# Eight more modulation blocks of layer 2 summed on VectorE, and a square moved to ScalarE

### What is the reference?

```python
def modulation(cvec, w_mod, b_mod):
    m = (jax.nn.silu(cvec) @ w_mod + b_mod)[..., None, :]
    return jnp.split(m, MOD_CHUNKS, axis=-1)

def layer(x, cvec, p, ctx):
    sh1, sc1, g1, sh2, sc2, g2 = modulation(cvec, p['w_mod'], p['b_mod'])
    h = rmsnorm(x, p['norm1_g']) * (1.0 + sc1) + sh1
    mix, ctx_tensors = token_mixers(h, p, ctx)
    x = x + g1 * mix
    h = rmsnorm(x, p['norm2_g']) * (1.0 + sc2) + sh2
    x = x + g2 * (jnp.square(jax.nn.relu(h @ p['w_mlp1'])) @ p['w_mlp2'])
    return x, ctx_tensors
```

### What was edited?

Blocks 8 to 15 of `mod1`, which went to TensorE directly, are summed on VectorE too, ahead of the twelve of `mod2`: 20 blocks in place of 12. Sums now also follow the second and fourth pair of `w_mlp1` units in a quarter. The one-hot products come four units after the last block of each four. The rows of `mod1` are read and put to use later, since they are complete later. The fp32 square of the relu'd rows, in both layers, is made by ScalarE ahead of its rounded square, in place of VectorE.

```diff
@@ -78,12 +78,13 @@
 FIRST_MOD2 = {("pool", 1): range(0, 4), ("xbc", 5): range(4, 8), ("xbc", 9): range(8, 12), ("pool", 3): range(12, 16),
               ("fill", 13): range(16, 20), ("fill", 17): range(20, 24), ("fill", 22): range(24, 28),
               ("fill", 27): range(28, 32)}
-NEXT_MOD = {6 * n + 5: range(MOD_GAP + 4 * n, MOD_GAP + 4 * n + 4) for n in range(4)}
-SUM_BLOCKS = 12
+NEXT_MOD = {5: [("mod1", i) for i in range(4, 8)], 39: [("mod2", i) for i in range(12, 16)]}
+SUM_LIST = [("mod1", i) for i in range(8, 16)] + [("mod2", i) for i in range(12)]
+SUM_BLOCKS = len(SUM_LIST)
 SUM_PLACES = 3
-SUM_AFTER = {1: range(SUM_PLACES)}
-SUM_AFTER.update({16 * ((p - 3) // 4) + 2 * ((p - 3) % 4) + 17: range(p, p + 1) for p in range(SUM_PLACES, SUM_BLOCKS)})
-HOT_AFTER = {16 * n + 19: n for n in range(SUM_BLOCKS // 4)}
+SUM_STEPS = [16 * q + j for q in range(4) for j in (3, 7, 9, 11, 13, 15)][0:SUM_BLOCKS]
+SUM_AFTER = {SUM_STEPS[p] + 4 if p else 1: p for p in range(SUM_BLOCKS)}
+HOT_AFTER = {SUM_STEPS[4 * m + 3] + 4: m for m in range(SUM_BLOCKS // 4)}
 
 
 def unit_order():
@@ -105,10 +106,9 @@
         for n, u in enumerate(fill[1:], 1):
             out += [u] + [(0, "mod2", m) for m in FIRST_MOD2.get(("fill", n), ()) if l == 0]
         out += run(l, "z", 8) + run(l, "gsb", 2, 2) + run(l, "so", 8) + run(l, "wo", 8)
-        mods = run(l + 1, "mod1", 16) + run(l + 1, "mod2", 4, SUM_BLOCKS) if l + 1 < DEPTH else []
-        out += mods[0:MOD_GAP]
+        out += run(l + 1, "mod1", MOD_GAP) if l + 1 < DEPTH else []
         for i in range(64):
-            out += run(l, "mlp", 1, i) + [mods[n] for n in NEXT_MOD.get(i, ()) if mods]
+            out += run(l, "mlp", 1, i) + [(l + 1,) + u for u in NEXT_MOD.get(i, ()) if l + 1 < DEPTH]
     return out
 
 
@@ -691,27 +691,28 @@
                     for b in range(4):
                         for kh in range(2):
                             tall(l, name, 2 * b + kh, w, l * D + kh * 512, b * 256)
-                later = []
-                if l + 1 < DEPTH:
+                later = l + 1 < DEPTH
+                if later:
                     columns_in(l + 1)
                     params_in(l + 1)
-                    later = [("mod1", i) for i in range(16)] + [("mod2", i) for i in range(SUM_BLOCKS, 32 - MOD_START - LATE)]
-                    for name, i in later[0:MOD_GAP]:
-                        mod(l + 1, name, i)
+                    for i in range(MOD_GAP):
+                        mod(l + 1, "mod1", i)
                 for j in range(64):
                     q, b, kh = j // 16, (j % 8) // 2, j % 2
                     if j % 16 < 8:
                         tall(l, "mlp", j, w_m1_r, l * D + kh * 512, q * 1024 + b * 256)
                     else:
                         tall(l, "mlp", j, w_m2_r, l * DFF + q * 1024 + kh * 512, b * 256)
-                    for n in NEXT_MOD.get(j, ()) if later else ():
-                        mod(l + 1, *later[n])
-                    for p in SUM_AFTER.get(j, ()) if later else ():
+                    for name, i in NEXT_MOD.get(j, ()) if later else ():
+                        mod(l + 1, name, i)
+                    if later and j in SUM_AFTER:
+                        p = SUM_AFTER[j]
+                        name, i = SUM_LIST[p]
                         if p == 0:
                             sp.wait_ge(m_ready, (l + 1) * KT)
                         if p >= SUM_PLACES:
                             sp.wait_ge(block_summed, p - SUM_PLACES + 1)
-                        k0, c0 = (l + 1) * D + (p % 4) * 256, (p // 4 + 4) * 512
+                        k0, c0 = (l + 1) * D + (i % 4) * 256, (i // 4 + (4 if name == "mod2" else 0)) * 512
                         sp.dma_start(sum_w[p % SUM_PLACES].rearrange("p (k n) -> p k n", k=2),
                                      w_mod_r[k0:k0 + 256, c0:c0 + 512].rearrange("(k p) n -> p k n", p=P))\
                             .then_inc(sum_loaded[p % SUM_PLACES], 16)
@@ -823,14 +824,17 @@
                                                stop=i >= (14 if name == "mod1" else 30), skip_group_check=True)
                     return ins
 
-                def sum_products(n):
-
-                    dst = seg_ps[:, 1, :]
-                    pe.wait_ge(block_summed, 4 * n + 4)
+                def sum_products(m):
+
+                    name, i = SUM_LIST[4 * m]
+                    n = i // 4
+                    first = (name, i) == ("mod2", 0)
+                    dst = seg_ps[:, name == "mod2", :]
+                    pe.wait_ge(block_summed, 4 * m + 4)
                     for q in range(4):
-                        v, cols = (q % 2, slice(256 * (q // 2), 256 * (q // 2) + 256)) if n else (q % 2, slice(0, 512))
-                        row = hot[:, 31 - 4 * n - v:63 - 4 * n - v] if n or q < 2 else c4[:, 30:62]
-                        ins = nc.tensor.matmul(dst[32 * q:32 * q + 32, cols], row, mod_sum[:, v, cols], start=n == 0, stop=False,
+                        v, cols = (q % 2, slice(0, 512) if first else slice(256 * (q // 2), 256 * (q // 2) + 256))
+                        row = c4[:, 30:62] if first and q >= 2 else hot[:, 31 - 4 * n - v:63 - 4 * n - v]
+                        ins = nc.tensor.matmul(dst[32 * q:32 * q + 32, cols], row, mod_sum[:, v, cols], start=first, stop=False,
                                                skip_group_check=True)
                     ins.then_inc(sum_read, 1)
 
@@ -1175,11 +1179,9 @@
                         if b == 0:
                             pe.wait_ge(m_ready, l * KT + 4 * kh + 4)
                         gemm_cm("wo", 2 * b + kh, bhi, blo, 4 * kh, kh == 0, kh == 1)
-                later = []
                 if l + 1 < DEPTH:
-                    later = [("mod1", i) for i in range(16)] + [("mod2", i) for i in range(SUM_BLOCKS, 32 - MOD_START - LATE)]
-                    for name, i in later[0:MOD_GAP]:
-                        gemm_mod(l + 1, name, i)
+                    for i in range(MOD_GAP):
+                        gemm_mod(l + 1, "mod1", i)
                 def out_transposes(k_range):
                     for k in k_range:
                         pe.wait_ge(x_mlp, DEPTH * 4 * KT + k + 1)
@@ -1203,13 +1205,13 @@
                             if j < 10:
                                 pe.wait_ge(hid_ready, (l * 4 + q) * KT + 4 * kh + 4)
                             gemm_cm("mlp", 16 * q + j, bhi, blo, 4 * kh, kh == 0, kh == 1)
-                        for n in NEXT_MOD.get(16 * q + j, ()) if later else ():
-                            gemm_mod(l + 1, *later[n])
+                        for name, i in NEXT_MOD.get(16 * q + j, ()) if l + 1 < DEPTH else ():
+                            gemm_mod(l + 1, name, i)
                         if l + 1 < DEPTH and 16 * q + j in HOT_AFTER:
                             sum_products(HOT_AFTER[16 * q + j])
                         if l + 1 < DEPTH and (q, j) == (0, 3):
                             row_transposes(l + 1)
-                        if l + 1 < DEPTH and (q, j) == (1, 9):
+                        if l + 1 < DEPTH and (q, j) == (2, 1):
                             mod_columns(l + 1, 0)
                         if l + 1 < DEPTH and (q, j) == (3, 15):
                             stats(l + 1, 0, (SUMMED[l + 1, 0] - 1,))
@@ -1282,8 +1284,10 @@
 
                 def mod_rows(of, part):
                     name = ("mod1", "mod2")[part]
-                    if of * 2 + part:
-                        done(name, (15, 31)[part], of=of)
+                    if of and part == 0:
+                        act.wait_ge(sum_read, 2)
+                    elif part:
+                        done(name, 31, of=of)
                     else:
                         act.wait_ge(mods_done, 1)
                     if of == 0 and part == 1:
@@ -1627,24 +1631,23 @@
 
                 for q in range(4):
                     for b in range(4):
-                        if l + 1 < DEPTH and (q, b) == (1, 3):
-                            mod_rows(l + 1, 0)
                         ahead("mlp", 16 * q + 2 * b + 1)
                         for m in range(2):
                             k = 2 * b + m
                             n = (l * 4 + q) * KT + k
                             act.wait_ge(scaled_ready, n + 1)
-                            if n >= 2:
-                                act.wait_ge(hid_sq, n - 1)
                             row = tb[:, 2 + k % 2, 0:T]
                             for v, (c, d) in enumerate(SEG):
                                 ins = nc.scalar.activation(row[:, c:d], tb[:, k % 2, c:d], ACT.Relu, bias=hbias[:, k % 2, v:v + 1])
                             ins.then_inc(relu_ready, 1)
                             act.wait_ge(relu_ready, n + 1)
+                            nc.scalar.activation(tb[:, k % 2, 0:T], row, ACT.Square).then_inc(hid_sq, 1)
                             nc.scalar.activation(bhi[k][:, :], row, ACT.Square).then_inc(hid_hi, 1)
```

(11 more changed lines are left out.)

### What does the profiler show before the change?

One profiled execution on the slowest core, in us unless ns is written; L12 is line 12 of the kernel. 1 busy time (PEld: TensorE's weight loads), 2 busy tenths in 40 slices (PEclk: granted clock), 3 DMA queues, 4 the chain that ended last, 5 costly groups with the idle time before them and its releaser, 6 DMA issues.

```text
span 1435.5 us, 20909 instructions
## 1 busy us (share of the span) xinstructions
PE 1407.6 (98%) x8209; PEld 1304.4 (91%) x8209; DVE 915.8 (64%) x1515; ACT 672.5 (47%) x1252; POOL 113.9 (8%) x102
## 2 busy tenths in 40 slices
PE   6999999899999999999999999999999999999998
PEld 3988888788899998999989998889989999999998
DVE  6677564675566676767666876667746675555562
ACT  4746545343635425252536565553435453434252
POOL 0000102320001000000010011041300010000000
PEclk9999999999999999999999999999999999999999
DMA  9665427575346667755336442355443434343431
GB/s 362 189 220 172 128 74 235 183 227 154 110 131 211 219 235 241 256 162 159 121 80 189 123 111 67 102 161 162 147 132 105 131 118 129 121 127 123 126 125 44
DMA packets 191193, 222.97 MB, mean 155 GB/s; under 512 B 11263, under 2 KB 156791, under 8 KB 191095
## 3 DMA queue, kind: packets, MB, share of 16 engines
q1 hardware_dynamic: 191094, 221.64, 48.8%
HBM read 217.58 MB, written 4.03 MB: 154 GB/s over the span
## 4 chain that ended last, share of the span: by engine, by line
PE 91%; DMA 3%; DVE 3%; ACT 1%; issue 1%; SPq 0%; POOL 0%; ACTq 0%; DVEq 0%
PE bank L778 24%; PE bank L779 24%; PE bank L780 24%; PE bank L798 2%; PE bank L799 2%; PE bank L800 2%; PE bank L822 1%; PE seg_ps L986 1%; PE y_ps L1075 1%; PE y_ps L1012 1%; PE y_ps L1106 1%; DMA back_rows<-acs_rows 1%; PE y_ps L1002 1%; DMA dts<-in_w_mod_dram 1%; DMA ahead_rows<-acs_rows 1%
## 5 line engine op out<-in xcount | busy, mean ns | idle before, releaser
L1690 DVE TENSOR_TENSOR wlo<-raw,whi 128x1024 fp32r<-128x1024 f32 (+1 forms) x288 | 351.8, 1229 | 208.7 <-ACT whi L1242 207.0
L778 PE MATMUL bank<-ahi,whi 128*128 128x384 f32 (+1 forms) x1280 | 443.3, 346 | 0.9 <-DVE wlo L1690 0.9
L1242 ACT CAST whi<-raw 128x1024 fp32r<-128x1024 f32 (+1 forms) x288 | 296.0, 1035 | 303.9 <-PE bank L780 207.5
L780 PE MATMUL bank<-ahi,wlo 128*128 128x384 f32 (+1 forms) x1280 | 432.9, 338 | 0.0
L779 PE MATMUL bank<-alo,whi 128*128 128x384 f32 (+1 forms) x1280 | 432.8, 338 | 0.0
L778 PE MATMUL bank<-bhi,whi 128*128 128x384 f32 x768 | 264.2, 344 | 0.5 <-DVE tb L1982 0.5
L779 PE MATMUL bank<-blo,whi 128*128 128x384 f32 x768 | 259.4, 338 | 0.0
L780 PE MATMUL bank<-bhi,wlo 128*128 128x384 f32 x768 | 259.3, 338 | 0.0
L778 PEld LDWEIGHTS bank<-ahi,whi 128*128 128x128 f32 x1280 | 241.3, 189 | 11.3 <-issue 8.3
L779 PEld LDWEIGHTS bank<-alo,whi 128*128 128x128 f32 x1280 | 241.4, 189 | 3.5 <-issue 2.9
L780 PEld LDWEIGHTS bank<-ahi,wlo 128*128 128x128 f32 x1280 | 241.1, 188 | 0.0
(11 more groups left out here) (280 smaller groups left out, 1431.4 us busy)
## 6 DMA issues: line engine op xcount, KB each, us to landing
raw<-in_w_mlp_dram SPq DMA_DIRECT2D x128, 512.0 KB, 3.6
raw<-in_w_in_dram SPq DMA_DIRECT2D x104, 512.0 KB, 4.0
raw<-in_w_mod_dram SPq DMA_DIRECT2D x64, 512.0 KB, 5.9
raw<-in_w_ssd_o_dram SPq DMA_DIRECT2D x16, 512.0 KB, 3.5
raw<-in_w_out_dram SPq DMA_DIRECT2D x16, 512.0 KB, 3.5
arena_g<-in_w_mod_dram SPq DMA_DIRECT2D x13, 512.0 KB, 4.5
arena_s<-in_w_mod_dram SPq DMA_DIRECT2D x12, 512.0 KB, 6.5
ahead_rows<-acs_rows SPq DMA_DIRECT2D x12, 512.0 KB, 5.3
```

Source lines behind the costliest of these rows:

```text
L778: nc.tensor.matmul(dst, uh[:, k, tm_cols(m)], hi[k0 + k], start=first and k == 0, stop=False)
L780: ins = nc.tensor.matmul(dst, ul[:, k, tm_cols(m)], hi[k0 + k], start=False, stop=last and k == 3)
L1242: nc.scalar.copy(dst, src).then_inc(hi_ready, 1)
L1690: nc.vector.tensor_tensor(rest, full, top.bitcast(F32), ALU.subtract).then_inc(lo_ready, 1)
```

### How long did it take before?

| | |
|---|---|
| median of 3 runs | 1440.29 us (1439.53 to 1440.70) |
| the profiled execution, its own time | 1437.26 us |
| its span | 1435.5 us |
| PE (TensorE matmul) busy | 1407.6 us, 98% |
| DVE (VectorE) busy | 915.8 us, 64% |
| ACT (ScalarE) busy | 672.5 us, 47% |
| POOL (GpSimd) busy | 113.9 us, 8% |
| granted clock of TensorE | 0.997 of full speed |
| mean DMA rate | 155 GB/s |

### What was expected?

TensorE was taken to bound layer 1's feed-forward stage; 2 x (1.85 - 0.57) = 2.56 us saved, with nothing from VectorE's sums or ScalarE's square reaching TensorE, gave 1437.8 us, range 1436.4 to 1439.7.

### Faster or slower?

About level: a run takes 0.46% more time than it did.

The changed kernel takes 1446.08 us in the median of seven runs (1441.54 to 1449.85), against 1440.05 us for the kernel before, run beside it (seven runs, 1435.64 to 1440.70). The ratio is 1.0046 with a 95% interval of 1.0028 to 1.0064. Run again later, it took 1447.47 us in eight runs against 1441.11 us in nineteen: 1.0040, interval 1.0025 to 1.0055. The change makes the kernel about 6 us slower.

The account below looks back on a forecast made before the run.

Parts of the forecast that it names:

- the strongest way to the other side: Layer 1 feed-forward: three summed blocks wait on VectorE for their buffer; with the longer square chain, about 1444 us; slower: 0.08.
- That single check: After the buffer wait, VectorE's sum, weight-tile split and hand-overs take about 4.6 us, against some 5 us until TensorE needs that tile.
- 1.3 us of room becomes about 0.8: Last low half of the squared rows: ScalarE's square adds about 0.5 us to its chain; nothing should reach TensorE.
- The price per place: If the adverse case happens, 1 us lost at each of the fifth, ninth and seventeenth summed blocks, plus 0.4 us per eight quarters.
- the saving: Layer 1 feed-forward, TensorE: two modulation groups of 1.85 us leave, two one-hot groups of 0.57 us enter; 2.56 us saved.

### Why was the prediction wrong?

The prediction was 1437.8 us, 2.5 us faster than before; the kernel came out about 6 us slower, at 1446 to 1447.5 us.

**The main cause.** The new order puts the first block of a new four ahead, in VectorE's queue, of the moment at which TensorE has read the sums of the last four. VectorE stands idle for 8.4 us there. The Trainium skill, page "TensorE: Matmul & The Clock Gate", section "Architectural detail: the array is 16× 32×32, not 1× 128×128", calls VectorE's queue a strict first-in first-out; the trace agrees, since nothing behind the blocked sum started in these 8.4 us. Where that falls shortly before a part with w_mlp1 units, VectorE is late through the whole part, and TensorE waits 2.26 to 2.29 us for the last low half, twice per execution. In the first profile the two gaps come to 4.85 us, against 2.56 us that the change saves. Behind each wait TensorE may also run at its lower clock level, for about 1.5 us more. With the one-hot products brought forward by two units, and nothing else changed, the kernel took 1436.76 us, at a ratio of 0.9983 to the kernel before (interval 0.9967 to 0.9998), and both waits were gone.

**The step that failed.** The prediction did name the wait, as the strongest way to the other side. It priced VectorE's delay only up to the next thing that TensorE needs from it: about 4.6 us of work after the wait against some 5 us until the next weight tile is due. That single check came out right; in both profiles of the changed kernel TensorE did not wait for that tile. The step that failed is to stop there. A delay of 8 us does not vanish when the first deadline is met. It is carried along the queue until there is slack to absorb it, and the pairs of rows up to the next hand-over, one of them with a new sum, have next to none: 7.35 us for a pair and 9.83 us with a sum, against 8.45 us of TensorE's time. The prediction had not added that up.

**The second half of the same step** is the move of the square, which the prediction passed with "1.3 us of room becomes about 0.8". The size was off, since 0.46 us of room were left with the square moved alone, but that is still enough as long as VectorE is on time: that kernel took 1439.35 us, ratio 0.9993, and TensorE never waited. But when VectorE is late, the pair is paced by the chain between the two engines, and the work moved off VectorE comes back as waiting: 1.38 and 1.10 us for each pair, 0.84 us more in all than when VectorE squares for itself. Four pairs of that are 3.3 us, more than the 2.26 us by which TensorE was kept waiting. With the square put back on VectorE, and the order left as in the change, VectorE still waited three times (24.8 us) and the kernel took 1438.15 us, ratio 0.9983, and TensorE waited for no low half of the rows. Neither part of the change is slow by itself; together they are.

**The price per place.** The prediction put 1 us on each of three places. It was 2.3 us on two of them and none on the third: with the one-hot products brought forward at the other two places alone, so that VectorE waits for 7.8 us at one place only, the kernel took 1439.08 us, ratio 0.9984, and TensorE waited for no low half of the rows. And it had no term for the clock. Over its 15 runs the changed kernel was granted 0.9924 of full speed in the mean, against 0.9942 for 35 runs and 0.9941 for 19 runs of the kernel before and 0.9947 to 0.9948 for the three variants of the changed kernel without the waits. At 1440 us that difference of 0.0018 is 2.6 us. Span times clock, as a rough measure of the work at full speed, is 1433.9 us for the changed kernel and 1430.1 us for the kernel before: 3.8 us from waiting, the rest of the 6 us from the clock. That the lower clock belongs to the two waits is shown in one of two profiles of the changed kernel. In the other the stage ran at full clock and the low stretches lay outside it, with no cause shown; of the remaining runs only the mean is known.

**What was right.** TensorE's own time bounds the stage, and the saving was sized well. With the release brought forward the stretch of the stage fell from 288.66 to 286.75 us, and without the 0.62 us that TensorE lost there to a late weight tile it would have fallen by 2.5 us, where 2.56 had been worked out. The time after that mending, 1436.8 us, lies in the predicted range.

### What carries over to other kernels?

When an engine must wait for a buffer, do not ask only whether the next consumer is served in time. Follow the lag: take the engine's work per step, waits on its partner included, against the bound engine's time per step, and see whether the lag is gone by the next hard deadline. And work moved to another engine takes load off only while the two overlap; on a chain between them it comes back as waiting, so test such a move together with whatever can make the chain late. Before placing a product that frees a buffer, look where its next writer stands in its queue: here two units made the difference between some 6 us slower and 2.4 us faster.

### What did the runs show of the hardware?

A gap of 2.3 us in TensorE's work, inside a stage in which it is otherwise busy without pause, was followed by about 3 us at the lower clock level in one profile (starts 0.32 us apart in place of 0.176) and by none in the other. A short wait can so cost over half as much again.

The same program varies by 10 us with the granted clock: 35 runs of the kernel before lay between 1436.08 and 1445.85 us, at 0.989 to 0.998. Outside the feed-forward stage all eight profiles show low stretches at about 255 to 270 us and in the last 10 us. Five show one at 970 to 985 us, three show one at 20 to 30 us, and the first profile of the changed kernel alone shows one at 320 to 330 us.

The variants also share a smaller loss. The load of the fourteenth block is issued only when TensorE has got through unit 39, since four direct blocks stand in the ring ahead of it; VectorE waits up to 4.5 us for it, and a weight tile comes 0.5 to 1.5 us late in four profiles. The issue of that load in the sync engine's queue, and then VectorE's timeline, in the second profile of the changed kernel, where TensorE ends unit 39 at about 640 us:

```profile
640.63 0.71 SPq L716 DMA_DIRECT2D arena_g<-in_w_mod_dram  x1
```
```profile
647.55 2.86 DVE L2204 SCALAR_TENSOR_TENSOR bt_cb<-arena_g,csil,bt_cb 128x512 f32<-128x512 f32 x4 [4.23 <-DMA arena_g<-in_w_mod_dram]
```

This was read from traces and not tried.
